# The tail of a decoder layer: residual and expert rows summed by TensorE for three of four token tiles

## The diff under test

For tiles 0, 2 and 3 TensorE forms the sum in PSUM: the residual times the identity, and each of the two expert rows times a diagonal matrix of its weights, two halves of 512 columns for each tile. VectorE makes the eight diagonals; the residual's products and four idle matmuls are placed ahead of the landing of the rows. For tile 1 VectorE adds as before. ScalarE squares from PSUM in halves, so VectorE adds two row sums. The final scaling is VectorE's for all four tiles; ScalarE's and GpSimd's part in it is gone. The order on both engines becomes tile by tile. Besides, VectorE's split of the last transposed activation comes ahead of a copy of an earlier result. The diff, without the parts that only name semaphores:

```diff
...
+SUM_TILES, TAIL_SPINS = (0, 2, 3), 4
...
+        ss, ss_half = sb("ss", [P, TILES]), sb("ss_half", [P, TILES])
...
@@ -221,6 +222,7 @@
         at[0] = 0
         x_slot3 = part(front, D)
         xT = part(front, 2 * WHOLE * P).rearrange("p (r c s) -> p r c s", r=2, c=WHOLE)
+        weight_diag = set0[:, 4 * D:4 * D + TILES * TOPK * P].rearrange("p (t k s) -> p t k s", t=TILES, k=TOPK)
         y_slot = wide[:, :].rearrange("p (r d) -> p r d", r=SETS)
         o_flat = o_all[:, :, :].rearrange("p c t -> p (c t)")
         at[0] = 0
...
@@ -310,6 +312,10 @@
         def wo_row(w, n):
 
             return w[:, bass.ds(n, 1), :].rearrange("p a d -> p (a d)")
+
+        def sum_bank(t, half):
+
+            return bank[{0: (0, 1), 2: (2, 3), 3: (7, 4)}[t][half]]
 
         def xT_chunks(lo, hi):
 
@@ -493,12 +499,6 @@
                     scatter(it, b)
 
 
-            pool.wait_ge(gain_in, 48)
-            for t in range(2):
-                pool.wait_ge(scaled, t + 1)
-                pool.tensor_tensor(h2_rows[:, t, :], h2_rows[:, t, :], gain_row[:, :], ALU.mult).then_inc(out_ready[t], 1)
-
-
         @block.tensor
         def _(pe):
             def spin(times, into, moving):
@@ -851,6 +851,28 @@
             turn_act(last, SETS - 1)
             spin(END_SPINS, bank[7], x_rows[:, 0, 0:512])
             down(last, SETS - 1, end=True)
+
+            def sum_rows(t, half, part):
+                w, src = (ident[:, :], x_rows[:, t, :]) if part == 0 else \
+                    (weight_diag[:, t, part - 1, :], y_pairs[t][:, (part - 1) * D:part * D])
+                return pe.matmul(sum_bank(t, half)[:, :], w, src[:, half * 512:(half + 1) * 512], start=(part == 0),
+                                 stop=(part == TOPK), skip_group_check=True)
+
+            for half in range(2):
+                pe.wait_ge(xT_ready[half], last * SETS + (SETS + 1))
+                sum_rows(0, half, 0)
+            for t in (2, 3):
+                for half in range(2):
+                    sum_rows(t, half, 0)
+            pe.wait_ge(y0_copied, last * SETS + SETS)
+            for _ in range(TAIL_SPINS):
+                pe.matmul(bank[5][:, :], ident[:, :], x_rows[:, 0, 0:512], start=True, stop=True)
+            pe.wait_ge(diag_ready, 1)
+            for t in SUM_TILES:
+                pe.wait_ge(y_in[t], 16)
+                for half in range(2):
+                    sum_rows(t, half, 1)
+                    sum_rows(t, half, 2).then_inc(summed, 1)
 
 
         @block.scalar
@@ -1120,27 +1142,21 @@
             own = Tally(act, act_end)
 
             def square_x(t):
-                act.wait_ge(x2_ready, TOPK * (t + 1))
-                act.activation(h2_rows[:, t, :], x_rows[:, t, :], ACT.Square, accum_out=ss[:, t:t + 1]).then_inc(sq2_done, 1)
+                if t not in SUM_TILES:
+                    act.wait_ge(x2_ready, TOPK)
+                    act.activation(h2_rows[:, t, :], x_rows[:, t, :], ACT.Square, accum_out=ss[:, t:t + 1]).then_inc(sq2_done, 2)
+                    return
+                for half, total in enumerate((ss, ss_half)):
+                    act.wait_ge(summed, 2 * SUM_TILES.index(t) + half + 1)
+                    act.activation(h2_rows[:, t, half * 512:(half + 1) * 512], sum_bank(t, half)[:, :], ACT.Square,
+                                   accum_out=total[:, t:t + 1]).then_inc(sq2_done, 1)
 
             def last_root(t):
                 root(var[:, t:t + 1], rs[:, t:t + 1], lambda: act.wait_ge(root_in, 12 + t), root_ready)
 
-            def scale_x(t):
-
-                act.wait_ge(refined, t + 1)
-                act.activation(h2_rows[:, t, :], x_rows[:, t, :], ACT.Copy, scale=rs[:, t:t + 1]).then_inc(scaled, 1)
-
-            square_x(0)
-            square_x(1)
-            last_root(0)
-            last_root(1)
-            scale_x(0)
-            square_x(2)
-            scale_x(1)
-            last_root(2)
-            square_x(3)
-            last_root(3)
+            for t in range(TILES):
+                square_x(t)
+                last_root(t)
 
 
         @block.vector
@@ -1558,55 +1574,48 @@
                 for b in range(SETS):
                     expert_step(it, b)
             split_down_low(last, SETS - 1, end=True)
+            split_actT_low(last, SETS - 1)
             evac_y1(last, SETS - 2)
-            split_actT_low(last, SETS - 1)
             evac_y1(last, SETS - 1)
 
 
             own = Tally(dve, end_own)
-
-            def combine(t, k):
-
-                if k == 0:
-                    dve.wait_ge(y_in[t], 16)
-                dve.scalar_tensor_tensor(out=x_rows[:, t, :], in0=y_pairs[t][:, k * D:(k + 1) * D],
-                                         scalar=weight[:, k, t:t + 1], in1=x_rows[:, t, :], op0=ALU.mult,
-                                         op1=ALU.add).then_inc(x2_ready, 1)
-                dve.wait_ge(x2_ready, TOPK * t + k + 1)
-
-            def last_variance(t):
-                dve.wait_ge(sq2_done, t + 1)
+            for t in range(TILES):
+                for k in range(TOPK):
+                    diag = dve.tensor_scalar(weight_diag[:, t, k, :], ident[:, :], weight[:, k, t:t + 1], None, ALU.mult)
+            diag.then_inc(diag_ready, 1)
+
+            def combine(t):
+
+                dve.wait_ge(y_in[t], 16)
+                for k in range(TOPK):
+                    dve.scalar_tensor_tensor(out=x_rows[:, t, :], in0=y_pairs[t][:, k * D:(k + 1) * D],
+                                             scalar=weight[:, k, t:t + 1], in1=x_rows[:, t, :], op0=ALU.mult,
+                                             op1=ALU.add).then_inc(x2_ready, 1)
+                    dve.wait_ge(x2_ready, k + 1)
+
+            def finish(t):
+
+                dve.wait_ge(sq2_done, 2 * t + 2)
+                if t in SUM_TILES:
+                    own.step(dve.tensor_tensor(ss[:, t:t + 1], ss[:, t:t + 1], ss_half[:, t:t + 1], ALU.add))
                 variance(var[:, t:t + 1], ss[:, t:t + 1], D)
-
-            def last_refine(t):
                 dve.wait_ge(root_in, 12 + t)
                 refine(var[:, t:t + 1], rs[:, t:t + 1], nt[:, t:t + 1])
-                if t < 2:
-                    dve.sem_inc(refined, 1)
-
-            def finish(t):
-
-                dve.scalar_tensor_tensor(out=h2_rows[:, t, :], in0=x_rows[:, t, :], scalar=rs[:, t:t + 1], in1=gain_row[:, :],
-                                         op0=ALU.mult, op1=ALU.mult).then_inc(out_ready[t], 1)
+                if t not in SUM_TILES:
+                    dve.scalar_tensor_tensor(out=h2_rows[:, t, :], in0=x_rows[:, t, :], scalar=rs[:, t:t + 1], in1=gain_row[:, :],
+                                             op0=ALU.mult, op1=ALU.mult).then_inc(out_ready[t], 1)
+                    return
+                for half in range(2):
+                    cols = slice(half * 512, (half + 1) * 512)
+                    final = dve.scalar_tensor_tensor(out=h2_rows[:, t, cols], in0=sum_bank(t, half)[:, :], scalar=rs[:, t:t + 1],
+                                                     in1=gain_row[:, cols], op0=ALU.mult, op1=ALU.mult)
+                final.then_inc(out_ready[t], 1)
 
             dve.wait_ge(gain_in, 48)
-            for t in range(2):
-                combine(t, 0)
-                combine(t, 1)
-            last_variance(0)
-            combine(2, 0)
-            last_variance(1)
-            last_refine(0)
-            combine(2, 1)
-            last_refine(1)
-            combine(3, 0)
-            last_variance(2)
-            combine(3, 1)
-            last_refine(2)
-            finish(2)
-            last_variance(3)
-            last_refine(3)
-            finish(3)
+            combine(1)
+            for t in range(TILES):
+                finish(t)
 
 
 # ---- launch: one core. Here data is only laid out: heads by pair in the order in which they are
```

More of the change, by code:

```diff
@@ L151, in decoder_layer @@
         br, gain2_c = sb("br", [P, ROUTES]), sb("gain2_c", [P, KC])
-        ss = sb("ss", [P, TILES])
+        ss, ss_half = sb("ss", [P, TILES]), sb("ss_half", [P, TILES])
         var, rs, nt = sb("var", [P, TILES]), sb("rs", [P, TILES]), sb("nt", [P, TILES])
@@ L279, in decoder_layer @@
         y_in = [sem(f"y_in{t}") for t in range(TILES)]
-        x2_ready, sq2_done, stored = sem("x2_ready"), sem("sq2_done"), sem("stored")
-        refined, scaled, out_ready = sem("refined"), sem("scaled"), [sem(f"out_ready{t}") for t in range(TILES)]
+        diag_ready, summed, x2_ready, sq2_done, stored = (sem(n) for n in ("diag_ready", "summed", "x2_ready", "sq2_done", "stored"))
+        out_ready = [sem(f"out_ready{t}") for t in range(TILES)]
         def hT_part(part, t, half):
```

## What the kernel has to compute

```python
y = jnp.zeros(hf.shape, f32)
for g in range(N_GROUPS):
    gate = jnp.einsum('bsd,edf->bsef', h, w_gate[g])
    up = jnp.einsum('bsd,edf->bsef', h, w_up[g])
    act = jax.nn.silu(gate) * up * combine[:, :, g, :, None].astype(h.dtype)
    y = y + jnp.einsum('bsef,efd->bsd', act, w_down[g]).astype(f32)
...
x = x + y                                             # in the layer
...
xf = x.astype(jnp.float32)                            # final RMSNorm
y = xf * lax.rsqrt(jnp.mean(xf * xf, axis=-1, keepdims=True) + NORM_EPS)
return (y * g.astype(jnp.float32)).astype(x.dtype)
```

## Where the time went without the edit

| | |
|---|---|
| time, median of 3 runs | 509.2 us (509.02 to 509.22) |
| the profiled execution | 510.16 us, its span 507.9 us |
| TensorE, VectorE, ScalarE, GpSimd busy | 91%, 68%, 55%, 21% of the span |
| last matmul of the kernel starts | 473.11 us |
| last scatter | 475.24 us, 3.24 us long by the chain of waits |
| the fetch of the first pair of rows, by the chain of waits | 4.73 us from 478.57 us |
| VectorE, 484 to 508 us | busy 19.15 of 24 us |
| ScalarE, GpSimd, TensorE there | 8.41, 4.68, 0.00 us |
| GpSimd's gain multiplies of tiles 0 and 1 | 2.34 us each, at 492.40 and 496.64 us |
| last tile, start of its variance to end of its refined root | 502.07 to 503.53 us |
| rate of the fetch of the rows, slices of about 1 us | 393 to 434 GB/s |
| store of a tile, issue to landing | 2.6 us |

### Profiler output for the unedited kernel

How to read it: one execution, slowest core, us unless ns; L and a number is a source line. 1 busy time by engine, 2 the same in 40 slices (tenths; PEclk the granted TensorE clock), 3 DMA queues, 4 the chain that set the end, 5 groups by cost and what they waited for, 6 DMA issues and landing times.

```text
span 507.9 us, 7298 instructions
## 1 busy us (share of the span) xinstructions
PE 461.1 (91%) x2322; PEld 350.3 (69%) x2322; DVE 343.6 (68%) x727; ACT 279.4 (55%) x550; POOL 106.0 (21%) x153
## 2 busy tenths in 40 slices
PE   7799999999999999999999988999999999999200
PEld 7776677777767667868778857777777777777100
DVE  3848474757565746649615777986986985987086
ACT  4525454545454568747511533876875875875142
POOL 3020000000000001011000005055545655563311
PEclk9999999999999999999999979999999999999855
DMA  8159121212121210000004492999999899720354
GB/s 286 41 177 372 44 83 41 83 41 83 41 83 41 83 43 9 33 2 0 2 0 178 169 355 94 395 425 422 413 414 368 348 386 390 304 99 20 121 246 165
DMA packets 17475, 87.59 MB, mean 172 GB/s; under 512 B 5631, under 2 KB 5759, under 8 KB 12720
## 3 DMA queue, kind: packets, MB, share of 16 engines
q1 hardware_dynamic: 12416, 79.27, 40.3%
q0 software_dynamic: 5040, 8.08, 4.3%
HBM read 85.04 MB, written 12.58 MB: 192 GB/s over the span
## 4 chain that ended last, share of the span: by engine, by line
PE 76%; DVE 11%; issue 4%; DMA 4%; ACT 3%; SPq 0%; DVEq 0%; ACTq 0%; POOL 0%; POOLq 0%
PE bank L529 23%; PE bank L794 4%; PE bank L799 4%; PE bank L801 4%; PE bank L800 4%; PE bank L555 3%; PE bank L653 3%; PE bank L654 3%; PE bank L655 3%; PE bank L566 3%; PE bank L821 3%; PE bank L576 3%; PE bank L825 3%; PE bank L823 3%; DVE x_rows L1572 2%
## 5 line engine op out<-in xcount | busy, mean ns | idle before, releaser
L913 ACT ACTIVATE attn<-attn,neg_max 128x128 f32<-128x128 f32 (+3 forms) x48 | 26.6, 557 | 54.4 <-DVE neg_max L1217 54.4
L529 PE MATMUL bank<-hT_high,w_qv_high 128*128 128x512 f32 x128 | 52.3, 409 | 1.1 <-DVE hT_low L1184 0.6
L529 PE MATMUL bank<-hT_low,w_qv_high 128*128 128x512 f32 x128 | 50.1, 392 | 0.0
L529 PE MATMUL bank<-hT_high,w_qv_low 128*128 128x512 f32 x128 | 49.9, 390 | 0.0
L1507 DVE TENSOR_TENSOR set_low<-set,gu_high 128x1024 fp32r<-128x1024 f32 x36 | 43.0, 1220 | 3.1 <-issue 1.4
L454 POOL TENSOR_SCALAR_AFFINE_SELECT wide<-wide 128x128 f32<-128x128 f32 x8 | 4.0, 515 | 184.6 <-ACT wide L984 184.6
L1057 ACT ACTIVATE gu_high<-set 128x1024 fp32r<-128x1024 f32 x36 | 37.1, 1063 | 5.3 <-issue 3.1
L799 PE MATMUL bank<-gu_high,xT_high 128*128 128x512 f32 x96 | 39.0, 407 | 0.0
L800 PE MATMUL bank<-gu_high,xT_low 128*128 128x512 f32 x96 | 37.6, 391 | 0.0
L479 POOL COPY scatter_at<-slot_to 128x1 int32 x16 | 18.7, 1169 | 69.8 <-DVE wide L1531 69.8
L1217 DVE CUSTOM_DVE_ANT_0 attn<-bank,attn 128x128 f32<-128x128 f32 (+3 forms) x48 | 21.9, 487 | 16.2 <-issue 15.6
(11 more groups left out here) (251 smaller groups left out, 1195.8 us busy)
## 6 DMA issues: line engine op xcount, KB each, us to landing
set<-w_expert SPq DMA_DIRECT2D x12, 2048.0 KB, 18.6
w_raw<-w_qkv SPq DMA_DIRECT2D x24, 512.0 KB, 3.5
set<-w_expert SPq DMA_DIRECT2D x12, 1024.0 KB, 19.7
attn<-w_expert SPq DMA_DIRECT2D x4, 2048.0 KB, 19.1
mixer_w<-w_out SPq DMA_DIRECT2D x1, 4096.0 KB, 14.4
attn<-w_expert SPq DMA_DIRECT2D x4, 1024.0 KB, 13.5
set<-y_dram SPq DMA_DIRECT2D x4, 1024.0 KB, 7.8
x_rows<-x SPq DMA_DIRECT2D x4, 512.0 KB, 6.0
```

Of the source, the lines that this page charges most:

```text
L529: mm = pe.matmul(dst[:, :], w_split[w][of_w][:, c, :], hT[of_h][:, c, :], start=(c + k == 0), stop=(c == KC - 1 and k == 2))
L913: act.activation(prob[:, u % 4, 0:w], prob[:, u % 4, 0:w], ACT.Exp, bias=neg_max[:, u:u + 1], scale=-1.0, accum_out=den[:, u:u + 1]).then_ ...
```

## A guess before measuring

The prediction took VectorE's chain after the first rows land to set the tail: ending at 500.9 against 504.84, 3.9 us less, plus 0.3 for the moved copy, 4.2 us less in all, giving 505.0 us, range 503.6 to 507.4.

## On the chip

Faster: a run takes 1.0% less time than it did.

The changed kernel takes 503.69 us (503.35 to 504.92, 4 runs) against 509.21 us (509.02 to 509.29, 4 runs): a ratio of 0.9896 with a 95% interval of 0.9879 to 0.9914, or 5.5 us less.

What follows compares the result with a forecast made beforehand.

Steps and rivals of the forecast that it cites:

- The collision with GpSimd: VectorE's tail chain: two operations stretched while GpSimd's gain multiply runs; removing both multiplies gives back about 4 us.
- The passes moved to TensorE: Tail after the landing: six of eight combine passes leave VectorE, 7.7 us; its chain then ends at 500.9 against 504.84.
- The order of copy and split: Ahead of the last down projection: the 0.69 us copy moved behind the activation split starts it earlier, counted as 0.3 us.
- TensorE's clock: Sums in the tail: TensorE keeps ahead, four matmuls taking 3.4 to 3.8 us, tile 3 summed by about 495, wanted at 497.
- the strongest way to a slower kernel: Tail sums: idle time halves TensorE's clock, four matmuls take 6.8 us, kernel about 511.5 us; slower was given 0.09.
- my rival: Tail sums at a halved TensorE clock: three tiles end near 503.5, kernel about 511.5 us; slower was given 0.09.
- the tiles' cost: VectorE after tile 1's passes: 1.7 + 1.5 us for each of three PSUM tiles, 1.5 + 1.3 for tile 1.

## Afterwards

### Why the prediction held, and which steps of it were off

**The main cause.** The end of the kernel is one chain on VectorE, from the landing of the first rows to its last pass, and the change shortened it from 21.44 to 16.90 us; that is 4.5 of the 5.5 us that the kernel gained (509.21 to 503.69). The forecast of 505.0 us held by its size, but only just: its range began at 503.6. Below, the mark is the start of the two idle matmuls ahead of the last down projection, which every kernel here has, and the tail is the stretch from the mark to the end of the span, 39.6 us before and 34.6 changed. Two things came off the chain. GpSimd's gain multiply, 2.34 us twice, had stretched two VectorE operations, from 0.16 to 2.28 and from 1.28 to 3.19 us, 4.0 us together. And six of eight passes of 1.31 us went to TensorE, 7.9 us. Most of that came back in other forms, and this is the sum as the two traces have it:

| on VectorE's chain | us |
|---|---|
| stretched operations gone | -4.0 |
| six passes gone | -7.9 |
| wait for the second pair of rows, formerly filled with tile 0's passes | +2.45 |
| final scaling of tiles 0 and 1, formerly on ScalarE and GpSimd (1.41 + 1.28) | +2.7 |
| addition of two half sums, three tiles | +0.6 |
| PSUM reads of tiles 2 and 3 (1.41 for 1.28) | +0.3 |
| waits for ScalarE's roots, 0.57 us for each of the three tiles where a pass had covered it, less two gaps of 0.15 us ahead of passes that are gone | +1.4 |
| sum | -4.5 |

The terms are read from the two timelines; no run isolated the line of the waits. It is the price of the new order, tile by tile: in the kernel before VectorE did a pass for another tile while ScalarE worked on three of the four roots.

**The collision with GpSimd: right.** The prediction took 4 us of the chain for it. With the final scaling moved to VectorE and nothing else changed, both operations had their short times (0.16 and 1.27 us), and the tail was 1.7 us shorter, about 4.0 less the two added passes, where 1.5 were expected. The kernel as a whole took 506.48 us, 3.1 less than the kernel before beside it; the 1.4 us between the two are open. The trace of the kernel before shows the form of the collision: GpSimd's multiply ran from 492.40 to 494.74 us and VectorE's small operation from 492.47 to 494.75; the other ran from 496.64 to 498.98 and VectorE's pass, begun at 496.87, ended at 500.06, 1.08 us behind it.

```profile
492.40 2.34 POOL L499 TENSOR_TENSOR wide<-wide,gain_row 128x1024 f32<-128x1024 f32 x1 [16.13 <-ACT wide L1132]
496.64 2.34 POOL L499 TENSOR_TENSOR wide<-wide,gain_row 128x1024 f32<-128x1024 f32 x1 [1.91 <-ACT wide L1132]
```

```profile
496.80 0.15 DVE L1153 TENSOR_SCALAR var<-ss 128x1 f32<-128x1 f32 x1
```

The stretched operations made next to no progress until GpSimd's instruction had ended. Not every VectorE operation did so: the one at 496.80 us, with one input in SBUF (the on-chip memory from which both engines read here), kept its 0.15 us inside the second multiply. The Trainium skill, "SBUF — State Buffer", section "Who interferes with whom", says that a VectorE instruction with two inputs in SBUF contends with a GpSimd instruction that reads SBUF, that one with at most one such input does not, and that the ports the two share are an exclusive lock. The trace agrees: both stretched instructions have two such inputs and began behind GpSimd's, and the ends meet within 0.01 us in the first case.

**The passes moved to TensorE: right in sum, and worth less than their busy time.** The prediction counted a wait of 2.5 us for tile 1's rows (2.45 measured), 2.6 us for its passes (2.60), and 3.2, 2.8, 3.2 and 3.2 us for the tiles after it; they took 3.0, 2.7, 3.0 and 3.1. This is the term that was off, 0.6 us too long in all, chiefly since I took each PSUM pass as 0.75 us on its own, and two back to back took 1.41 us, with the next small operation starting 1.33 us after their start. Two changed kernels show what the moves are worth: with tile 0 summed on VectorE again the chain was 16.78 us against 16.90, so that move bought nothing, as VectorE had to wait for tile 1's rows in any case; with tile 3 summed on VectorE the chain was 2.3 us longer, two passes of 1.31 us less what PSUM costs. With only the final scaling moved and all eight passes on VectorE in the old order the chain was 19.55 us, so the three tiles on TensorE and the new order are worth 2.65 us together, hardly more than tile 3 alone. Tile 2 was not moved back by itself; these numbers leave about 0.4 us for it, which is an estimate that takes the parts to add up; with the passes it lost, the new order also uncovered waits.

**The order of copy and split: right in kind, too small in size.** 0.3 us were predicted; with the copy put back first, the tail was 0.5 us longer, all of it ahead of the landing. The prediction had cut the copy's 0.69 us to 0.3 because the same copy releases a scatter on GpSimd's queue. The queue took less back: the last down projection began 0.6 us earlier after the mark, and the last scatter 0.5 us earlier.

**TensorE's clock: the safe side was right, the price of the other was wrong.** The prediction had TensorE ahead of VectorE, and it was, by 1.8 us on the last tile, at a granted clock of 1.00, the level of 2.4 GHz, after 1.42 us of idle time. As the strongest way to a slower kernel it said that a halved clock would last through all twelve matmuls and cost about 6.5 us (511.5 us). That step was wrong. With the ten matmuls ahead of the landing left out, so that TensorE idled for 10.4 us and began the sums at 0.50 (1.2 GHz), the clock was back at 1.00 less than 6.4 us later, the twelve matmuls took 13.3 us, and only the first tile came late: VectorE waited 2.21 us for it. The chain was 2.2 us longer; the kernel took 505.71 us and was still faster than before. With the four idle matmuls alone left out, 4.9 us of idle time were followed by sums that began at 0.50 as well, and the tail was 1.9 us longer. So the idle matmuls earn 1.9 us, and a lost clock would have cost this change about 2 us of its gain, not all of it. The Trainium skill, "TensorE: Matmul & The Clock Gate", section "What's actually happening", calls the throttled state the default, which activity releases. The trace agrees: 0.50 while the first sums ran, 1.00 later in the same unbroken row of matmuls. By that rule the sums themselves can bring the clock back, which my rival left out when it had them run at half speed to the end.

**What the sum missed.** 505.0 us were predicted, 4.2 less; 503.69 were measured, 5.5 less. Of the missing 1.3 us, 0.6 are the tiles' cost and 0.15 the stretch ahead of the landing, which shrank by 0.45 us instead of 0.3. The rest, 0.5 us between the 5.0 us that the traces give the tail and the 5.5 measured, is not explained by the tail. The part of the kernel ahead of it, the same in both, took 468.29 and 467.02 us in the two traces and between 466.67 and 469.34 in six more, so half a us is within what one execution differs from the next. That the time still fell inside the range, 0.1 us from its lower end, is therefore partly luck.

### What to carry to other kernels

Work taken off the engine that sets the end is worth its time only where that engine has nothing to wait for in its place: the same two passes were worth 2.3 us behind the landing of the data and nothing ahead of it. A multiply handed to GpSimd as relief can cost VectorE more than it saves; look for a small VectorE operation that takes a few us at the same moment. Summing on another engine one tile at a time can uncover waits that other passes had filled, here 0.57 us for each of three tiles. When TensorE is to take work after a pause, keep it busy up to the start, and compare kernels from a mark that both share, since a clock dip elsewhere moved the span by 1.4 us here, a quarter of what the whole change gained.

### What the runs showed of the hardware

- The clock came back within the work itself. In the kernel with ten matmuls left out it was 0.50 at 486 to 488 us and 1.00 from 490, with matmuls of 512 columns in one row since 483.64. I had expected it to stay low.
- Idle time of 4.88 us ahead of the sums had cost the clock, as had 10.41 us; 1.42 and 1.50 us had not, nor gaps of 1.2 us between tiles' sums.
- TensorE's clock also fell without a pause in the work. In the kernel before it had run matmuls of 20 columns without a gap from 291.61 us; the clock was 1.00 until 294 us and 0.50 from 296 to 300, while four matmuls of 512 columns ran. From one trace to the next the mean from 294 to 302 us was between 0.57 and 1.00, with the same instructions.
- A VectorE operation with two inputs in SBUF took 2.28 instead of 0.16 us beside a GpSimd multiply of 2.34 us; one with a single input kept its 0.15 us.
